# Row sums of squares taken from the transposed x, with earlier load places and a K start by half blocks, in an eight-core hybrid encoder layer

## The diff under test

- The four row loads go. ACT squares each of the 16 tiles of transposed x, DVE adds the squares up, and four PE matmuls with a column of ones (`row_sums`) after K0 give the sums by token. The keys leave PSUM unscaled; x's mean square goes into the epsilon of the k norm instead.
- Three more early places for loads (`low`, `q`, `soft`), and three of the seven homes that the K stage uses are free one to two units sooner. In the order of loads, the places of the row loads go to weight units.
- K begins by blocks: the first half unit of K weights comes in two loads of 256 KB, with the high and low parts made for each block on its own.
- The units of x for the sums lie in memory as whole rows of 8 KB per partition.
- The two turns of the gated rows stand one unit later each in PE's order. `factors` and the zeroing of `q_diag` move behind the k rotations, and PE does one more small matmul on the line of vectors at the start.

```diff
-RAW_PLACES += [("keys", n, 0, UNIT_OF["Q0", 3]) for n in range(2)]
-RAW_PLACES += [("ring", n, K_END, NEVER) for n in range(STREAM)]
+RAW_PLACES += [("keys", n, 0, UNIT_OF["Q0", 3]) for n in range(2)] + [("low", 0, 0, UNIT_OF["Q0", 3])]
+RAW_PLACES += [("q", 0, 0, UNIT_OF["Q1", 0]), ("soft", 0, 0, UNIT_OF["C0", 0])]
+STREAM_FREE = {0: UNIT_OF["K0", 5] + 1, 2: UNIT_OF["K0", 5] + 1, 4: UNIT_OF["K0", 6] + 1}
+RAW_PLACES += [("ring", n, STREAM_FREE.get(n, K_END), NEVER) for n in range(STREAM)]
...
-for _w in "T0 K0 K1 T1 F K2 F F K3 T2 S0 F K4 S1 F K5 T3 S2 F K6 S3 F K7".split():
+for _w in "T0 K0 K1 T1 F K2 F F K3 F T2 K4 F F K5 F F T3 K6 F F K7".split():
...
-GATED_TURN_AT = {("C1", 2, 2): 0, ("B1", 0, 0): 1}
+GATED_TURN_AT = {("C1", 3, 2): 0, ("B1", 1, 0): 1}
...
-    k_sq = [at("k_sq0", conv_area, [P, 2, NB]), at("k_sq1", soft + 8 * K, [P, 2, NB])]
+    k_sq = [at("k_sq0", mix_area, [P, 2, NB]), at("k_sq1", soft + 8 * K, [P, 2, NB])]
...
-    x_nat = [at("x_nat0", soft, [P, D]), at("x_nat1", q_area, [P, D])]
+    xt_sq = [at(f"xt_sq{n}", mix_area + n * 2 * K, [P, SEQ]) for n in range(2)]
+    xt_sum = at("xt_sum", h_area, [P, SEQ])
...
-            return x.rearrange("(t p) (m d) -> m p t d", p=P, d=NB)[m]
+            return x_u[m]
...
-                for k in range(2):
-                    sp.dma_start(xt_raw[0][:, k, :], x_t[:, k * SEQ:(k + 1) * SEQ]).then_inc(s_xt_first[k], 16)
-                    sp.dma_start(dst[:, k * half:(k + 1) * half],
-                                 w_k[0][:, k * half:(k + 1) * half]).then_inc(s_raw[SLOT[0]] if k else s_k_first, 16)
+                sp.dma_start(xt_raw[0][:, 0, :], x_t[:, 0:SEQ]).then_inc(s_xt_first[0], 16)
+                for b in range(2):
+                    sp.dma_start(dst[:, b * NB:(b + 1) * NB], w_k[0][:, b * NB:(b + 1) * NB]).then_inc(s_k_first[b], 16)
+                sp.dma_start(xt_raw[0][:, 1, :], x_t[:, SEQ:2 * SEQ]).then_inc(s_xt_first[1], 16)
+                sp.dma_start(dst[:, half:2 * half], w_k[0][:, half:2 * half]).then_inc(s_raw[SLOT[0]], 16)
                 src = x_t[:, 2 * SEQ:UK * SEQ].rearrange("p (k s) -> p k s", s=SEQ)
                 sp.dma_start(xt_raw[0][:, 2:UK, :], src).then_inc(s_xt[0], 16)
-            def load_rows(t):
-                if t >= 2:
-                    sp.wait_ge(s_ssq, t - 1)
-                sp.dma_start(x_nat[t % 2][:, :], x[t * P:(t + 1) * P, :]).then_inc(s_x[t], 16)
...
-            for t in range(ST):
-                r = x_rstd[:, t:t + 1]
-                pool.wait_ge(s_ssq, t + 1)
-                pool.tensor_scalar(r, x_ssq[:, t:t + 1], 1.0 / D, EPS, ALU.mult, ALU.add).then_inc(s_rstd, 1)
-                pool.wait_ge(s_rstd, 2 * t + 1)
-                pool.tensor_tensor(r, r, half_power[:, 0:1], ALU.pow).then_inc(s_rstd, 1)
...
+            k_norm(0, 0)
+            pool.wait_ge(s_ms, 2)
+            pool.tensor_tensor(x_rstd[:, :], x_ms[:, :], half_power[:, 0:ST], ALU.pow).then_inc(s_rstd, 1)
+            k_norm(0, 1)
+            k_norm(1, 0)
+            k_norm(1, 1)
...
+                if n == 0:
+                    for b in range(2):
+                        act.wait_ge(s_k_first[b], 16)
+                        act.activation(k_hi[0][:, b, :], k_rows(w_raw, u, kk)[:, b, :], ACT.Copy).then_inc(s_k_hi, 1)
+                    return
                 if u >= 2:
                     act.wait_ge(s_used, u - 1)
                 act.activation(k_hi[n % 4][:, :, :], k_rows(w_raw, u, kk), ACT.Copy).then_inc(s_k_hi, 1)
-            def x_square(t):
-                act.wait_ge(s_x[t], 16)
-                act.activation(x_nat[t % 2][:, :], x_nat[t % 2][:, :], ACT.Square,
-                               accum_out=x_ssq[:, t:t + 1]).then_inc(s_ssq, 1)
+            def x_square(k):
+                n = k // UK
+                if k == 0:
+                    dst = xt_sum
+                else:
+                    dst = xt_sq[k % 2]
+                    if k >= 3:
+                        act.wait_ge(s_xsum, k - 2)
+                act.activation(dst[:, :], xt_raw[n % XT][:, k % UK, :], ACT.Square).then_inc(s_xsq, 1)
...
             def keys_out(b):
                 if b == 0:
                     act.wait_ge(s_k0, 1)
-                    act.wait_ge(s_rstd, 2 * ST)
                 else:
                     act.wait_ge(s_used, K_END)
                 for t in range(ST):
-                    act.activation(rot_a[:, b, t, :], bank[:, 4 * b + t, :], ACT.Copy, scale=x_rstd[:, t:t + 1]).then_inc(s_kout, 1)
+                    act.activation(rot_a[:, b, t, :], bank[:, 4 * b + t, :], ACT.Copy).then_inc(s_kout, 1)
                 k_square(b, 0)
                 k_square(b, 1)
             def k_square(b, pair):
                 act.wait_ge(s_kout, ST * b + 2 * (pair + 1))
+                if b == 0:
+                    act.wait_ge(s_xsum, KT - 1)
...
                     turned_hi(2 * u + kk)
+                    x_square(2 * u + kk)
                     keys_hi(u, kk)
                 if u == 0:
                     act.wait_ge(s_line, 16)
                     act.activation(mask_r[:, :], line[:, LINE:LINE + SEQ], ACT.Copy).then_inc(s_mask, 1)
                     act.dma_start(cs[:, :, :, :], rope_cs).then_inc(s_cs, 16)
-                if 3 <= u < 3 + ST:
-                    x_square(u - 3)
...
+                dve.wait_ge(s_xsq, k + 1)
...
+            def x_sum(k):
+                dve.wait_ge(s_xsq, k + 1)
+                if k > 1:
+                    dve.wait_ge(s_xsum, k - 1)
+                dve.tensor_tensor(xt_sum[:, :], xt_sum[:, :], xt_sq[k % 2][:, :], ALU.add).then_inc(s_xsum, 1)
+            def row_means():
+                dve.wait_ge(s_ssq, 1)
+                dve.tensor_scalar(x_ms[:, :], bank[:, SSQ_BANK, 0:ST], 1.0 / D, EPS, ALU.mult, ALU.add).then_inc(s_ms, 1)
+                dve.wait_ge(s_ms, 1)
+                dve.tensor_scalar(x_eps[:, :], x_ms[:, :], EPS, None, ALU.mult).then_inc(s_ms, 1)
             def keys_lo(u, kk):
                 n = 2 * u + kk
-                dve.wait_ge(s_k_hi, n + 1)
+                if n == 0:
+                    for b in range(2):
+                        dve.wait_ge(s_k_hi, b + 1)
+                        dve.tensor_tensor(k_rows(w_lo, u, kk)[:, b, :], k_rows(w_raw, u, kk)[:, b, :],
+                                          k_hi[0][:, b, :].bitcast(F32), ALU.subtract).then_inc(s_k_lo, 1)
+                    return
+                dve.wait_ge(s_k_hi, k_made(n))
...
-                dve.wait_ge(s_kms, 2 * n + 1)
-                ins = dve.tensor_scalar(k_rstd[:, n % 2, :], k_ssq[:, :], 1.0 / DK, EPS, ALU.mult, ALU.add)
-                ins.then_inc(s_kms, 1)
                 shape = [P, 2, 8, DK]
                 tables = [rope_k[:, w, ts, :].unsqueeze(2).to_broadcast(shape) for w in range(2)]
                 view = [a.rearrange("p t (g e) -> p t g e", e=DK) for a in (rot_a[:, b, ts, :], rot_b[:, :, :])]
                 rotate(view[0], view[1], view[0], tables[0], tables[1], s_krot, 4 * n)
+                if n == 0:
+                    row_means()
+                    dve.wait_ge(s_ms, 2)
+                dve.wait_ge(s_kms, 3 * n + 1)
+                for t in range(2):
+                    ins = dve.tensor_scalar(k_rstd[:, n % 2, 8 * t:8 * t + 8], k_ssq[:, 8 * t:8 * t + 8], 1.0 / DK,
+                                            x_eps[:, 2 * pair + t:2 * pair + t + 1], ALU.mult, ALU.add)
+                    ins.then_inc(s_kms, 1)
...
+                    if 2 * u + kk > 0:
+                        x_sum(2 * u + kk)
...
-            dve.wait_ge(s_ssq, ST)
-            dve.memset(q_diag[:, :, :], 0.0).then_inc(s_zero, 1)
-            factors()
+            lambdas()
             k_rotate(0, 0)
             k_rotate(0, 1)
             add_bottom(q_nat[:, 0:NB], "Q0")
             k_rotate(1, 0)
             k_rotate(1, 1)
             add_bottom(q_nat[:, NB:2 * NB], "Q1")
+            factors()
             q_rotate()
+            dve.memset(q_diag[:, :, :], 0.0).then_inc(s_zero, 1)
...
+            def row_sums():
+                pe.wait_ge(s_xsum, KT - 1)
+                pe.wait_ge(s_ones, 2)
+                pe.wait_ge(s_kout, ST)
+                for t in range(ST):
+                    ins = pe.matmul(bank[:, SSQ_BANK, t:t + 1], xt_sum[:, t * P:(t + 1) * P], ones_col[:, :], start=True, stop=True)
+                ins.then_inc(s_ssq, 1)
...
+                pe.matmul(bank[:, LINE_BANK - 1, 0:LINE // 2], ones[:, :], line[:, 0:LINE // 2], start=True, stop=True)
...
                     if name == "Q0":
-                        pe.wait_ge(s_kout, ST)
+                        row_sums()
+                    if name == "C0":
+                        pe.wait_ge(s_ms, 1)
...
+def by_units(rows):
+    return np.ascontiguousarray(rows.reshape(ST, P, D // NB, NB).transpose(2, 1, 0, 3)).reshape(D // NB, P, UNIT)
```

(59 more changed lines are left out.)

## The computation

```python
xn = rms_norm(x, attn_norm_w)
proj = xn @ w_in                       # q, k, v, gate_b, gate_c, hc
q = rope(rms_norm(q, q_norm_w)); k = rope(rms_norm(k, k_norm_w))
attn = rms_norm(diff_attention(q, k, v, lam), subln_w, 1e-5) * (1 - lam_init)
conv = gate_b * causal_depthwise_conv(gate_c * hc, conv_w)
h = x + concat([attn, conv]) @ w_out
fn = rms_norm(h, ffn_norm_w)
out = h + (silu(fn @ w_gate) * (fn @ w_up)) @ w_down
```

## Baseline

| What | before |
|---|---|
| time, median of 3 runs | 688.16 us (687.35 to 710.22) |
| profiled execution | 690.43 us; span of its slowest core 688.8 us, of all cores 681.9 to 688.8 us |
| busy PE / DVE / ACT / POOL | 544.8 / 146.9 / 127.0 / 46.1 us |
| DMA moved | 219.90 MB, mean 319 GB/s over the span |
| loads of x by rows (x_nat) | 4 of 1024.0 KB |
| loads of x for the sums (w_raw from in_x) | 4 of 1024.0 KB |

### Profiler output for the unedited kernel

One profiled execution on the slowest core, in us unless ns is written; L12 is line 12 of the kernel. 1 busy time (PEld: TensorE's weight loads), 2 busy tenths in 40 slices (PEclk: granted clock), 3 DMA queues, 4 the chain that ended last, 5 costly groups with the idle time before them and its releaser, 6 DMA issues.

```text
span 688.8 us, 7178 instructions; the slowest of 8 cores (681.9 to 688.8 us)
## 1 busy us (share of the span) xinstructions
PE 544.8 (79%) x2614; PEld 250.8 (36%) x2614; DVE 146.9 (21%) x223; ACT 127.0 (18%) x193; POOL 46.1 (7%) x53
## 2 busy tenths in 40 slices
PE   4999999999999999899976566666666566676565
PEld 2888873232337778333321122121112111121111
DVE  3423349545352101331110010010100100000000
ACT  4334542323233222122100010010100100000000
POOL 2001218400110000000000000000000000000000
PEclk9999999998999999999999999999999999999999
DMA  8989959999799998999999999999999999999994
GB/s 240 325 270 333 336 190 323 338 338 338 225 306 344 326 349 293 297 335 336 341 345 332 328 346 337 334 344 332 343 342 335 343 330 343 343 340 338 331 339 166
DMA packets 32643, 219.90 MB, mean 319 GB/s; under 512 B 3617, under 2 KB 3617, under 8 KB 6690
## 3 DMA queue, kind: packets, MB, share of 16 engines
q1 hardware_dynamic: 32240, 218.64, 94.8%
q10 hardware_dynamic: 370, 0.82, 0.5%
HBM read 218.92 MB, written 0.52 MB: 319 GB/s over the span
## 4 chain that ended last, share of the span: by engine, by line
SPq 44%; PE 36%; DMA 10%; DVE 5%; issue 3%; ACT 1%; POOL 0%; DVEq 0%; ACTq 0%; POOLq 0%
SPq L499 44%; PE bank L1259 6%; DMA w_raw<-in_w_gate 5%; DMA w_raw<-in_w_down 4%; PE bank L1173 4%; PE bank L1174 4%; PE bank L1175 4%; PE bank L1242 4%; PE bank L1211 2%; PE bank L1230 2%; PE bank L1212 2%; PE bank L1213 2%; PE bank L1246 2%; PE bank L1296 1%; DMA w_raw<-in_w_k 1%
## 5 line engine op out<-in xcount | busy, mean ns | idle before, releaser
L1259 PE MATMUL bank<-w_raw,fn_t 128*64 128x512 f32 x704 | 166.0, 599 | 70.7 <-DMA w_raw<-in_w_up 36.6
L1259 PE MATMUL bank<-w_raw,hid_t 128*64 128x512 f32 x352 | 86.8, 612 | 51.0 <-DMA w_raw<-in_w_down 51.0
L1259 PEld LDWEIGHTS bank<-w_raw,fn_t 128*64 128x64 f32 x704 | 50.8, 136 | 177.5 <-issue 177.3
L658 ACT ACTIVATE bottom<-bank 64x512 f32<-64x512 f32 x40 | 23.8, 594 | 346.9 <-PE bank L1259 344.2
L1259 PEld LDWEIGHTS bank<-w_raw,hid_t 128*64 128x64 f32 x352 | 26.0, 138 | 111.1 <-issue 111.1
L1173 PE MATMUL bank<-k_hi,xt_hi 128*128 128x512 f32 x128 | 50.6, 395 | 5.7 <-DVE w_lo L851 5.7
L1174 PE MATMUL bank<-w_lo,xt_hi 128*128 128x512 f32 x128 | 50.3, 393 | 0.0
L1175 PE MATMUL bank<-k_hi,xt_lo 128*128 128x512 f32 x128 | 50.3, 393 | 0.0
L875 DVE TENSOR_TENSOR resid<-bank,resid 64x512 f32<-64x512 f32 x8 | 5.5, 683 | 141.2 <-PE bank L1259 141.2
L1242 PE MATMUL bank<-w_raw,own_t 128*64 128x512 f32 x128 | 34.0, 628 | 0.0
L1259 PE MATMUL bank<-w_raw,mix_t 128*64 128x512 f32 x128 | 30.5, 622 | 1.1 <-DVE mix_t L1030 1.1
(11 more groups left out here) (134 smaller groups left out, 422.3 us busy)
## 6 DMA issues: line engine op xcount, KB each, us to landing
w_raw<-in_w_gate SPq DMA_DIRECT2D x44, 1024.0 KB, 33.6
w_raw<-in_w_up SPq DMA_DIRECT2D x44, 1024.0 KB, 33.0
w_raw<-in_w_down SPq DMA_DIRECT2D x44, 1024.0 KB, 34.4
w_raw<-in_w_in SPq DMA_DIRECT2D x40, 1024.0 KB, 21.1
w_raw<-in_w_out SPq DMA_DIRECT2D x16, 1024.0 KB, 16.4
w_raw<-in_w_k SPq DMA_DIRECT2D x7, 1024.0 KB, 15.0
x_nat<-in_x SPq DMA_DIRECT2D x4, 1024.0 KB, 14.1
w_raw<-in_x SPq DMA_DIRECT2D x4, 1024.0 KB, 17.5
```

The costliest lines, as they stand in the source:

```text
L658: act.activation(bottom[:, n % 2, :], bank[OWN:P, BANK[name], :], ACT.Copy).then_inc(s_bottom, 1)
L1259: ins = pe.matmul(dst, operand[:, k, :], w_raw[SLOT[u]][:, kk * NB:(kk + 1) * NB], start=k < 2, stop=k >= last - 1)
```

## A guess before measuring

PE was taken to set the time up to 280 us, the loads from about 300 us. Terms 2.5 + 1.3 + 3 - 1 = 5.8 us gave 682.5 us, range 676.5 to 688.5.

## Measured

Change in run time: +0.73%.

The changed kernel takes 692.8 us (median of 7 runs), the kernel before 688.4 us beside it: a ratio of 1.0073, with a 95% interval of 1.0053 to 1.0093, so it is slower by about 5 us.

A forecast was written before the change was run, and what follows sets the result against it.

The forecast's parts named there:

- The 1 us allowed for the longer chain of the k rotation: K rotation: x's row sums, means on DVE and later square root factor on POOL lengthen the chain, costing 1 us.
- The clock lost at 160 to 180 us: Gated-row stage: clock 0.83 means 3.4 us of work lost; about 3 us return if the wait causes it.
- The wait of 1.3 us for those rows: PE's wait for the gated rows: turning them later takes it away, saving 1.3 us.
- the 4.3 us forecast for wait and clock: Gated-row stage: 1.3 us from the removed wait plus about 3 us from the clock coming back.
- The 2.5 us for bringing the first K weights in two smaller loads: Start of K: about 1.1 us from halved high and low parts, 1 to 2 us from 256 KB landing first.
- the 4 MB and the early places turn into longer waits for places: Loads before 280 us: nearly all of the row loads' 12.5 us brings nothing; if carried past 280 us, 670 us.
- PE sets the time up to 280 us: Before the loads take over from about 300 us, only what lets PE reach 280 us sooner shortens the time.
- The feared slower way: K stage: squares and sums delay high and low parts, PE waits some 0.5 us per 16 tiles, loses clock; 697 us.

## Looking back

### Why the prediction was wrong

It forecast a gain of 5.8 us, to 682.5 us; measured was a loss of about 5 us, to 692.8 us (ratio 1.0073, interval 1.0053 to 1.0093).

The main cause is where the square root factor of the k norm is made. The change puts x's mean square into that factor, so DVE makes its mean behind the rotation of each pair of key rows instead of ahead of it. POOL then raises it to the power -0.5, which took 3.21 us beside the rotation before and takes 3.1 to 3.8 us behind it now. Between the end of DVE's sums of squares (k_ssq) and the start of POOL's product lay 4.7 us before (99.99 to 104.68 us) and 7.5 us after (98.58 to 106.05 us), and the product itself grew from 1.90 to 2.69 us. PE takes the turned keys at fixed steps and waits there 6.9 us instead of 1.2. Behind these waits the granted clock is 0.91 over 100 to 140 us on every core, where it was 1.00. Together, from the first product behind the keys' own block (K0) to the fourth turn of keys, PE took 24.6 us on every core before and 33.0 to 33.3 us after: 8.6 us more. With the mean put back ahead of the rotation in the changed kernel (the first pair without x's row mean) the wait was 1.0 us, the clock 1.00, and the time 0.9958 of the kernel before; against the changed kernel's 1.0073 that is 8 us. With the mean moved alone in the kernel before, PE waited 7.3 us (on cores 2 and 3), and cores with a granted clock of 0.98 or more took 688.3 instead of 680.9 us.

Point by point:

- The 1 us allowed for the longer chain of the k rotation is the term that failed: it measured 8.6 us. The prediction saw the later power on POOL but took no duration for it, and no loss of clock. The trace of before had what was needed for the waits: 3.21 us for the power, covered by the rotation, only 1.05 us between its end and the start of the product, and PE already waiting 0.95 us for that product. What moves behind the rotation has just the last addition (1.23 us) to hide behind, so some 2 us or more had to show at the two turns, the first and the third, at which PE already waited.
- The clock lost at 160 to 180 us, put at about 3 us that come back when the gated rows are turned one unit later, was mis-sized. The wait of 1.3 us for those rows went as forecast, but the clock had fallen to 0.83 on two of eight cores, one of them the slowest core, whose row was read, and to 0.91 on a third. From the fourth turn of keys to the last product of V, the stretch with the gated turns in it, PE takes 145.1 us on every core after the change, within 0.1; before, it took 150.0 us on the two cores, 148.3 on the third and 146.8 or 146.9 on the other five. So the 4.3 us forecast for wait and clock came on two cores (4.9), and 1.7 us on most. The later turns alone gave 0.9985 (0.9967 to 1.0003), about 1 us and not clear of the noise. The time is that of the slowest of eight cores, and two cores without the loss stood at 687.8 and 687.9 us beside 688.8.
- The 2.5 us for bringing the first K weights in two smaller loads were too large: the first matmul of K0 starts at 10.51 instead of 11.87 us, 1.4 us earlier, and the matmuls of the row sums at the end of K0 take 0.95 us. The first product behind K0 starts 0.9 us earlier in the mean of the cores.
- That the 4 MB and the early places turn into longer waits for places held. After the change the DMA share is 0.51 at 160 to 180 us and 0.74 at 180 to 200 us, and the kernel before with row loads cut by 3 MB (and so a row mean from a quarter of the columns) took 1.0013 of its time.
- That PE sets the time up to 280 us held, and carries PE's loss to the end: the last product of V starts at 278.7 instead of 273.4 us (medians of the cores), and from there to the end of the span it is 412.3 and 412.1 us. In the mean of the cores that product starts 5.0 us later, and the stages add up to it: 0.9 us earlier behind K0, 8.6 us lost up to the fourth turn, 2.7 us won from there.
- The feared slower way, squares and sums that hold PE within K0, did not come: PE is busy 80 of 80 us from 20 to 100 us.

### What to carry to other kernels

When a change puts a new input into a step that had run beside another engine's work, price that step as if it stood alone behind the new input, with its duration from the trace and the slack at its consumer, before counting any saved bytes. Count bytes and buffers only in the stages where the loads are what is waited for. And read a loss of clock on all cores before booking its return: the slowest core's row may show what one or two cores had.

### What the runs showed of the hardware

- POOL's power on 128x16 values takes 3.21 us beside the rotation, longer than its product over 128x1024 values (1.90 us), and 0.56 us on 128x1.
- In the changed kernel POOL's product over the first pair took 2.69 us, from 106.05 us on, instead of 1.90; and the second pair's two means on DVE, 128x8 each, took 2.02 us, against 0.36 in the first pair:

```profile
101.64 0.36 DVE L940 TENSOR_SCALAR k_rstd<-k_ssq,x_eps 128x8 f32<-128x8 f32 x2 [0.18 <-DVE x_eps L871]
...
105.76 1.22 DVE L917 TENSOR_TENSOR rot_a<-rot_a,rope_k 128x1024 f32<-128x1024 f32 x1
106.91 2.02 DVE L940 TENSOR_SCALAR k_rstd<-k_ssq,x_eps 128x8 f32<-128x8 f32 x2
```

  DVE's multiplication (L917) had begun ahead of the product and ends at 106.98 us; the means end at 108.93 us, just behind the product (106.05 + 2.69 = 108.74 us). In the kernel with the mean behind the rotation for the first pair only, the product began first and took 1.90 us, and the multiplication took 2.82 us (core 2):

```profile
106.28 1.90 POOL L579 TENSOR_TENSOR rot_a<-rot_a,k_rstd 128x1024 f32<-128x1024 f32 x1
```
```profile
106.44 2.82 DVE L917 TENSOR_TENSOR rot_a<-rot_a,rope_k 128x1024 f32<-128x1024 f32 x1
```

  PE's wait at the first turn was 2.52 us there and 3.31 us in the changed kernel, 0.79 us apart, as are the two products. The Trainium skill, "SBUF — State Buffer", section "SBUF: two separate sides", says that DVE and GpSimd take a shared port pair as an exclusive lock: a GpSimd operation, and a DVE operation that runs in a two-port mode or, beside a GpSimd one that reads SBUF, has two inputs there, hold it for the whole instruction, and whichever starts second blocks. These products and multiplications agree, though no run isolates it. Beside POOL's power no such block shows, and there the rows decide against the page: in the kernel before it ran from 100.41 to 103.62 us, and DVE's multiplication of the same size, begun at 101.59 us, took 1.23 us.
- Waits of 3.31 and 3.58 us at the turns were followed by a fall of PE's clock on every core. A wait of 2.52 us at the same place, in the kernel with the mean late for the first pair only, was followed by one on core 7 (0.91 over 100 to 120 us) and by none on cores 2, 3 and 6. A wait of 1.3 us at the gated rows was followed by a fall on three of eight cores.
